# Quarter pieces of MLP work, later weight casts, and DMA transposes in the last layer of an eight-core encoder

## The edit

MLP pieces are issued in quarters of two matmuls, at a quarter of a position each; the evacuation steps of ScalarE and others stay one per piece, at 0.76 behind its start. Score matmuls run three ahead of the probability matmuls instead of two. The casts of a slot start at position 15 and not at 0.5, and only 24 MLP slabs of the first item are cast on the way in; the other eight are cast DRAM to DRAM behind the gate and output steps of the first mixer. VectorE's memset that masks the spatial weights, with its wait for their load, moves from the start of a layer to ahead of its first layer norm. For the four items of the last layer (k > 13) the normed tokens go to hnM by a DMA transpose on SyncE's queue, and VectorE multiplies by the gain in place; TensorE's transposes of them are left out.

```diff
 
+DIRECT = 24
 CASTS = [44, 44, 58, 72, 88, 99, 110, 122, 133, 145, 152, 159, 167, 176]
...
     for j in range(32):
-        out.append((j, ("up", k, j)))
-        out.append((j + 1.05, ("sqr", k, j)))
+        out += [(j + 0.25 * q, ("up2", k, j, q)) for q in range(4)]
+        out += [(j + 0.76, ("up", k, j)), (j + 1.05, ("sqr", k, j))]
     for hf in range(2):
...
                 at = 32 + 16 * hf + 4 * s + t
-                out.append((at, ("down", k, hf, s, t)))
+                out += [(at + 0.25 * q, ("down2", k, hf, s, t, q)) for q in range(4)]
+                out.append((at + 0.76, ("down", k, hf, s, t)))
                 if s == 3:
-                    out.append((at + 0.1, ("fsq", k, hf, t)))
+                    out.append((at + 0.8, ("fsq", k, hf, t)))
     return out
...
         x.append((("k", k, 0), 0.6))
-    x += [(("S", k, 0), 0.3), (("S", k, 1), 0.3)]
+    x += [(("S", k, 0), 0.3), (("S", k, 1), 0.3), (("S", k, 2), 0.3)]
     if l == 2:
...
                 x.append((("k", k, p + 1), 0.3))
-        if n + 2 < 80:
-            x.append((("S", k, n + 2), 0.7 if n % 5 else 0.9))
+        if n + 3 < 80:
+            x.append((("S", k, n + 3), 0.7 if n % 5 else 0.9))
         x.append((("V", k, n), 0.2))
...
     kind, k = step[0], step[1] if len(step) > 1 else None
-    if kind == "up":
+    if kind == "up2":
         return "m", k, [step[2] // 2]
-    if kind == "down":
-        return "m", k, [16 + step[2] * 8 + 2 * step[3] + i for i in range(2)]
+    if kind == "down2":
+        return "m", k, [16 + step[2] * 8 + 2 * step[3] + step[5] // 2]
     names = {"v": lambda: [("v", 2 * step[2] + i) for i in range(2)], "u": lambda: [("u", step[2] // 2)],
...
     own = range(CASTS[slot], CASTS[slot + 1]) if slot + 1 < len(CASTS) else range(0)
-    return [(0.5 + 63 * (i + 0.5) / len(own), ("cast", n)) for i, n in enumerate(own)]
+    return [(15.0 + 48.0 * (i + 0.5) / len(own), ("cast", n)) for i, n in enumerate(own)]
 
...
     for (ring, k, place), n in begun.items():
-        if k == 0:
+        if k == 0 and (ring == "x" or place < DIRECT):
             early.setdefault(next(i for i, st in enumerate(raw) if slabs_of(st)[:2] == (ring, k) and place in slabs_of(st)[2]), []).append((ring + "st", n))
...
         plan += [("mld", n) for n in {("v", 0, 1, 3): (2,), ("u", 0, 5): (3,), ("u", 0, 7): (4, 5)}.get(step, ())]
+        if step[0] in ("gmul", "out") and step[1] == 0:
+            plan.append(("cast", 12 + DIRECT + step[2] + (4 if step[0] == "out" else 0)))
     return plan, uses, begun
...
 
-        c_w = {b: sem(f"cast{b}") for b in range(11, len(SLABS) // 4)}
+        c_w = {b: sem(f"cast{b}") for b in range(9, len(SLABS) // 4)}
         m_slot = [sem(f"mslot_in{i}") for i in range(MRING)]
...
         m_turn = [sem(f"turn{t}") for t in range(4)]
+        m_over = [sem(f"over{t}") for t in range(4)]
 
...
 
-        direct = {ring: sum(1 for k, _ in USES[ring] if k == 0) for ring in "mx"}
+        direct = {"m": DIRECT, "x": len(mixer_slabs(0))}
 
...
                         sp.wait_ge(m_kept[n % MRING], 16 * ((n - MRING) // MRING + 1))
-                    if k == 1:
+                    if k == 1 and place < DIRECT:
                         sp.wait_ge(m_kept[place % MRING], 16 * (place // MRING + 1))
...
                     sp.dma_start(out=VPp[b].rearrange("p w d -> p (w d)"), in_=v_d[g - 1, :, p, :]).then_inc(m_va[b], 16)
+                if kind == "tr" and step[1] == "n" and step[2] > 13:
+                    _, ph, k, t = step
+                    sp.wait_ge(*a_hs.at(ph, k, t))
+                    sp.wait_ge(*p_up.at(k - 1, 31))
+                    sp.dma_start_transpose(out=hnM[:, :, tcol(t)], in_=hs[HSN[ph, k, t] % NHS][:, :]).then_inc(m_over[t], 16)
                 if kind == "turn":
...
                 kind = step[0]
-                if kind in ("up", "down"):
-                    piece = (p_up if kind == "up" else p_down), step[1:]
                 if kind == "mld" and step[1] < direct["m"]:
...
                     pool.dma_start(out=bsz[0:1, :], in_=bs_d[l:l + 1, :]).then_inc(m_bs, 16)
+                if kind in ("up", "down", "gate", "out"):
+                    piece = {"up": p_up, "down": p_down, "gate": p_gate, "out": p_out}[kind], step[1:]
                 if kind == "cast":
...
                     pe.wait_ge(*d_set.at("start"))
-                if kind == "up":
-                    _, k, j = step
-                    if j == 0:
+                if kind == "up2":
+                    _, k, j, q = step
+                    if j == 0 and q == 0:
                         for t in range(4):
...
                     w = mslab(k, j // 2)[:, :].rearrange("p (kc n) -> p kc n", kc=8)
-                    claim(upbank[k, j], (a_relu, (k, j)))
-                    i = mm8(bank(upbank[k, j]), lambda kc: w[:, kc, tcol(j % 2)], lambda kc: hnM[:, kc, :])
-                    i.then_inc(*p_up.tick(k, j))
-                if kind == "down":
-                    _, k, hf, s, t = step
+                    if q == 0:
+                        claim(upbank[k, j], (a_relu, (k, j)))
+                    for kc in (2 * q, 2 * q + 1):
+                        i = pe.matmul(bank(upbank[k, j]), lhsT=w[:, kc, tcol(j % 2)], rhs=hnM[:, kc, :], start=(kc == 0), stop=(kc == 7))
+                    if q == 3:
+                        i.then_inc(*p_up.tick(k, j))
+                if kind == "down2":
+                    _, k, hf, s, t, q = step
                     b = MLP_BANKS[t]
-                    if s == 0:
+                    if s == 0 and q == 0:
                         claim(b, *([(d_copy, (k, t))] if hf == 0 else [(d_fin, (k, t))]))
-                    for jj in range(8):
+                    for jj in (2 * q, 2 * q + 1):
                         j = 8 * s + jj
...
                         i = pe.matmul(bank(b), lhsT=hidT[:, j, tcol(t)], rhs=w[:, jj % 4, :], start=(j == 0), stop=(j == 31))
-                    i.then_inc(*p_down.tick(k, hf, s, t))
-                if kind == "tr":
+                    if q == 3:
+                        i.then_inc(*p_down.tick(k, hf, s, t))
+                if kind == "tr" and (step[1] == "x" or step[2] < 14):
                     _, ph, k, t = step
...
                         prior = next(e for e, i in HSN.items() if i == n - NHS)
-                        act.wait_ge(*p_tr.at(*prior))
+                        if prior[0] == "n" and prior[1] > 13:
+                            act.wait_ge(m_over[prior[2]], 16 * (prior[1] - 13))
+                        else:
+                            act.wait_ge(*p_tr.at(*prior))
                     r = cols(ph, t)[:, 2:3]
...
                     dve.wait_ge(m_gT, 16)
-                if kind == "ws":
+                if kind == "ln" and step[2] == 0 and where(step[1])[1] == 0:
                     l = where(step[1])[0]
...
 
-                    dve.wait_ge(*p_tr.at(ph, k, t))
-                    if ph == "n":
+                    if ph == "x" or k < 14:
+                        dve.wait_ge(*p_tr.at(ph, k, t))
+                    if ph == "n" and k > 13:
+                        hT = hnM[:, :, tcol(t)]
+                        dve.wait_ge(m_over[t], 16 * (k - 13))
+                        i = dve.tensor_tensor(out=hT, in0=hT, in1=gain((l * 4 + 2) * 8), op=ALU.mult)
+                    elif ph == "n":
                         if k:
```

## The computation

```python
def gmlp_spatial_gating(h, w_in, ln_g, ln_b, w_s, b_s, w_out):
    uv = jax.nn.gelu(h @ w_in)
    u, v = jnp.split(uv, 2, axis=-1)
    v = layer_norm(v, ln_g, ln_b)
    ...
    return (u * gate) @ w_out

def sq_relu_mlp(h, w_up, w_down):
    return jnp.square(jax.nn.relu(h @ w_up)) @ w_down

def reference(...):
    for layer in range(4):
        if layer < 2:
            m = gmlp_spatial_gating(rms_norm(h, g[0]), ...)
        else:
            # each 64-frame chunk attends to itself and the 8 before it;
            # one K/V from the stream after layer 1, learned bias, softmax
            m = chunk_band_attention(rms_norm(h, g[0]), ...)
        h = h + rms_norm(m, g[1])
        f = sq_relu_mlp(rms_norm(h, g[2]), w_up[layer], w_down[layer])
        h = h + rms_norm(f, g[3])
    return h
```

## Where the time went without the edit

| what | value |
|---|---|
| median of 3 runs | 3809.78 us |
| profiled execution | 3768.3 us |
| its span on the slowest core | 3766.7 us (cores 3719.3 to 3766.7 us) |
| TensorE matmuls busy | 3212.2 us (85%) |
| VectorE / ScalarE busy | 1822.5 us (48%) / 1419.8 us (38%) |
| mean granted TensorE clock of that core | 0.966 |
| idle of TensorE before tr, for hs, 180 to 1900 us | 139.7 us in 30 waits, longest 17.5 us |
| the same, 1900 to 2900 us / 2900 to 3700 us | 33.9 us in 21 / 12.5 us in 19 |
| idle of TensorE for weight slabs, 180 to 1900 us | 10.7 + 3.5 us |
| DMA transposes actT<-U (32), median to landing | 3.3 us |
| exp on ScalarE, mean of 640 | 630 ns |
| weight casts w_half<-w (132), 512 KB, median to landing | 7.7 us |

### Its profile

How to read it: one execution, slowest core, us unless ns; L and a number is a source line. 1 busy time by engine, 2 the same in 40 slices (tenths; PEclk the granted TensorE clock), 3 DMA queues, 4 the chain that set the end, 5 groups by cost and what they waited for, 6 DMA issues and landing times.

```text
span 3766.7 us, 59722 instructions; the slowest of 8 cores (3719.3 to 3766.7 us)
## 1 busy us (share of the span) xinstructions
PE 3212.2 (85%) x17968; PEld 1528.2 (41%) x17968; DVE 1822.5 (48%) x4408; ACT 1419.8 (38%) x2399; POOL 90.2 (2%) x184
## 2 busy tenths in 40 slices
PE   3598989898989898989888878888897888879798
PEld 1243434343434443444344344443444444444443
DVE  3434444444444444444355455554656565565651
ACT  2223333323232323232453443534535354444531
POOL 0000000000000000000000000000000000000000
PEclk9799999999999999999999999999999999999999
DMA  7699676879585867676745757548575463646443
GB/s 145 168 214 238 189 191 180 212 184 223 166 208 162 218 179 207 173 206 188 232 150 162 212 152 215 166 143 222 163 195 180 133 216 113 225 146 209 139 146 123
DMA packets 223715, 686.44 MB, mean 182 GB/s; under 512 B 56688, under 2 KB 82544, under 8 KB 220784
## 3 DMA queue, kind: packets, MB, share of 16 engines
q1 hardware_dynamic: 212496, 589.80, 49.3%
q0 software_dynamic: 10912, 92.81, 15.7%
HBM read 695.55 MB, written 140.59 MB: 222 GB/s over the span
## 4 chain that ended last, share of the span: by engine, by line
PE 66%; DMA 14%; ACT 7%; issue 6%; DVE 6%; DVEq 0%; SPq 0%; ACTq 0%; POOL 0%; POOLq 0%
PE PS L663 38%; PE PS L690 21%; DMA h_kept<-h 5%; DMA h<-h_kept 4%; ACT U L904 3%; DVE U L1089 3%; ACT hs L837 2%; PE PS L778 2%; PE PS L698 2%; PE PS L799 2%; DMA h<-x 2%; ACT junk L810 1%; DMA w_half<-mslot 1%; DMA mslot<-w 1%; DMA U<-wsT 1%
## 5 line engine op out<-in xcount | busy, mean ns | idle before, releaser
L663 PE MATMUL PS<-hnM,mslot 128*128 128x512 bf16 x4608 | 1075.5, 389 | 12.6 <-DMA mslot<-w_half 10.7
L690 PE MATMUL PS<-mslot,hidT 128*128 128x512 bf16 x4608 | 1056.3, 380 | 3.5 <-DMA mslot<-w 3.5
L663 PEld LDWEIGHTS PS<-hnM,mslot 128*128 128x128 bf16 x4608 | 455.1, 100 | 558.1 <-issue 63.2
L690 PEld LDWEIGHTS PS<-mslot,hidT 128*128 128x128 bf16 x4608 | 444.9, 98 | 507.7 <-issue 13.7
L1089 DVE TENSOR_TENSOR U<-PS,U 128x512 f32<-128x512 f32 (+3 forms) x1024 | 453.4, 485 | 230.4 <-PE PS L778 179.9
L860 ACT ACTIVATE rtmp<-PS 128x512 bf16<-128x512 f32 x576 | 342.7, 595 | 522.6 <-PE PS L663 501.8
L904 ACT ACTIVATE U<-U 128x512 bf16<-128x512 f32 x640 | 400.7, 630 | 340.4 <-DVE U L1089 326.0
L1026 DVE TENSOR_TENSOR hidT<-rtmp 128x512 bf16<-128x512 bf16 x576 | 236.0, 422 | 339.1 <-ACT rtmp L860 335.1
L663 PE MATMUL PS<-xslot,actT 128*128 128x512 bf16 x1472 | 336.8, 384 | 24.5 <-DMA xslot<-w 19.0
L799 PE MATMUL PS<-U 128*128 128x65 bf16 x2560 | 181.4, 194 | 205.9 <-ACT U L904 170.2
L810 ACT ACTIVATE junk<-PS 128x512 bf16<-128x512 f32 (+1 forms) x216 | 159.5, 738 | 519.6 <-PE PS L690 297.9
(11 more groups left out here) (67 smaller groups left out, 1934.8 us busy)
## 6 DMA issues: line engine op xcount, KB each, us to landing
mslot<-w_half SPq DMA_DIRECT2D x544, 512.0 KB, 5.4
xslot<-w_half SPq DMA_DIRECT2D x212, 512.0 KB, 6.1
w_half<-w POOLq DMA_DIRECT2D x132, 512.0 KB, 7.7
U<-rb SPq DMA_DIRECT2D x64, 640.0 KB, 5.5
h_kept<-h SPq DMA_DIRECT2D x56, 512.0 KB, 12.4
h<-h_kept SPq DMA_DIRECT2D x56, 512.0 KB, 10.1
mslot<-w POOLq DMA_DIRECT2D x32, 512.0 KB, 11.2
w_half<-mslot SPq DMA_DIRECT2D x32, 512.0 KB, 13.3
```

The source lines that it names most:

```text
L663: i = pe.matmul(out, lhsT=lhs(kc), rhs=rhs(kc), start=(kc == 0), stop=(kc == 7))
L690: i = pe.matmul(bank(b), lhsT=hidT[:, j, tcol(t)], rhs=w[:, jj % 4, :], start=(j == 0), stop=(j == 31))
```

## Timing with the edit

Faster: a run takes 8.6% less time than it did.

The changed kernel takes 3471 us (runs of 3470.41, 3471.01 and 3472.92 us). Against the runs of the kernel before, 3782.75 and 3809.78 us, the ratio is 0.9144 with a 95% interval of 0.9067 to 0.9222: 8.6% faster. Executions in which one die ran at a lower clock are left out of every time given here.

What follows compares the result with a forecast made beforehand. TensorE was taken to bound the kernel, with about 550 us idle. Opening 12, stream 70, attention 85 and DMA transposes 13, less 10 for packed casts, make 170 us: 3810 - 170 = 3640 us, range 3530 to 3750 us.

Steps and rivals of the forecast that it cites:

- its two large terms: Gains counted in the stream's waits, 70 us of about 170, and in attention, 85 us of 203.
- TensorE sets the time and its idle time is the stake: Whole kernel: TensorE busy for 3212 of 3766.7 us; what can be won is its idle time, about 550 us.
- Casts that share the queues with the stream's store and load lengthen the wait for the norm: Waits before the transposes: without early casts, store and load shorten by a quarter to a third; 70 us back.
- ScalarE's order (no relu ahead of ready norm work): Stream's waits: ScalarE no longer takes a relu ahead of ready norm work; counted within the 70 us.
- Quarters and the score lead give back 85 us of 203 in attention: Waits before probability matmuls: quarters spread whole pieces of 1.73 us, three scores run ahead; 85 us back.
- The opening gains 12 us: Kernel start: moving the mask's memset starts first projections some 20 us sooner; slab ring takes part back; 12 us.
- DMA transposes save 13 us: Last layer: 16 transpose groups leave TensorE, with up to 12.5 us of waits; landings of 3.3 us; 13 us saved.
- Packed casts cost 10 us: MLP slots: casts packed into 48 positions cost perhaps 10 us, with slab traffic changing little.
- a starved weight ring: MLP slots: packed casts cost 15 us in each of twelve, giving 3890 us; slower by over 2%, chance 0.03.

## Looking back

### Why the way was right and the size was not

The kernel went from about 3796 us (two runs, 3782.75 and 3809.78) to 3471 us, ratio 0.9144. (A slot, below, is the time of one item's MLP; slots 1 to 8 hold gMLP mixers, 9 to 12 the attention of layer 2, 13 to 16 that of the last layer.) The main cause is the later start of the weight casts: with the casts of a slot put back to its beginning, and everything else of the change kept, the kernel took 3627 us, 156 us more. Second is the grain of TensorE's MLP work: with whole pieces of eight matmuls it took about 3585 us, 114 us more. The forecast was 3640 us from a sum of 170 us, with 3530 us as the lower end of its range, which the time undercut by 59 us; the sum missed mainly in its two large terms, and most in the one for the stream's store and load.

**TensorE sets the time and its idle time is the stake: right.** Its idle time (span less busy time) fell by 221 us, from 554.5 to 333.8, and its busy time by 77, in which the clock has a part, the transposes left out of it, and the records that are missing. The forecast said nothing of the clock. In the eight gMLP slots of the kernel before the mean granted clock was 0.96 of 2.4 GHz while each slot had 12 to 20 us of waits for the scaled tokens, and 1.00 in the changed kernel with 2 to 4 us of them; with the casts early again it was 0.96 again. The mean hides two levels: in slot 4 the granted clock was 0.50 from 914.2 to 931.1 us, during and just behind a wait of 16.1 us before the transposes, and 1.00 from there to 1095 us. The Trainium skill ("TensorE: Matmul & The Clock Gate", "What's actually happening") says that a gate sets the array's clock to half or full rate by how busy it has been lately; the trace agrees with 0.50 there and 1.00 behind it. For the price: slots 1 to 8 shrank by 115 us, TensorE's recorded waits in them by about 101 (133 to 32); the clock is in the remaining 14. TensorE's busy time there fell by as much for the same work, from 1296 to 1281 us (medians of the eight cores).

**Casts that share the queues with the stream's store and load lengthen the wait for the norm: right in mechanism, mis-sized.** The prediction took 70 us back of about 170, on the idea that store and load would both shorten by a quarter to a third. The store did (12.4 to 8.3 us at the median), the load by a tenth (10.1 to 9.1 us). The failed step is what that is worth: I took some 40% off the wait, near the share by which the transfers were to shorten. But a wait is what is left of a chain after the work that covers it. TensorE had other work for most of this chain. The load of slot 5 in the kernel before (start us, us, what), and TensorE's waits for the scaled tokens in slots 1 to 8, before and after (us in total, times, longest):

```profile
1082.18 17.90 DMA h<-h_kept
```

```profile
PE PS L698 <- ACT hs L837: 122.4, 24, 17.5
...
PE PS L712 <- ACT hs L854: 24.1, 38, 1.7
```

In slot 5 the load that the norm waited for (the second block's) landed 39.0 us into the slot before and 25.7 us after, and those 13 us took away nearly the whole wait of 14.7 us in that slot; in the eight gMLP slots it fell from 122.4 to 24.1 us. Undone alone, this part is worth 156 us, not 70. The Trainium skill ("DMA: Bandwidth & Descriptors", "Queues, rings and completion order") says that each DMA engine takes turns between the queue rows that have work, packet by packet; the trace agrees in that a cast issued beside the store, on another queue, goes with a store of 11.8 us, and 8.3 us without (medians of the kernels with early and late casts); the taking of turns itself no run here shows.

**ScalarE's order (no relu ahead of ready norm work) as part of that term: wrong.** With whole pieces, the relu early or late in ScalarE's order gave about 3585 us both times, and the gMLP slots, where this was to help, were longer with the late relu (by 16 us over slots 1 to 8, medians of the eight cores).

**Quarters and the score lead give back 85 us of 203 in attention: right in kind, too small in time.** The two waits before the probability matmuls, for exp and for O's normaliser, fell by 80 us, from 203.1 to 123.3, close to the 85. That is partly luck, since the time gained is larger: undoing the quarters alone costs 114 us. Nor does the recorded wait tell this size: in the last layer's four slots whole pieces cost 54.5 us, of which 31 are recorded waits of TensorE (125.5 against 94.7 us) and some 21 are longer busy time (714.9 us against 693.9 in the kernel with only the mask's memset put back, whose records are whole). Part of that is the clock: in these slots it was at the lower of its levels for 50 us with whole pieces, 38 of them busy, against 26 us, 20 of them busy, in that other kernel. If the busy time there runs at half pace, this makes about 9 us (an estimate). The rest I read as stalls hidden in matmul durations, since in the profile a matmul's duration (379 ns) is longer than its pace (216 ns) and a stall shorter than the difference isn't seen; that is argued, and no run shows it.

With quarters in place the lead of three is worth nothing over the whole kernel: with a lead of two and quarters the kernel took 3459 to 3468 us. With whole pieces it was probably worth something, but no run tried it. By subtraction: in the last layer's slots, where no casts run, the kernel with whole pieces took 843.0 us, though it has the DMA transposes, which cost 16 us; the kernel before took 847.4 us. The third score is the only other change in these slots, and about 20 us are left for it. In slots 9 to 12 the same two kernels took 977.0 and 1029.6 us, of which the later casts account for 37, and about 16 are left. The waits before the probability matmuls point the same way: 203.1 us before, 138.7 with whole pieces and a lead of three, 123.3 in the changed kernel.

**The opening gains 12 us: right in kind, somewhat small.** The first MLP matmul came 27 us earlier, of which the next slot, 6.8 us longer, takes some back. With the mask's memset put back alone it came at 165.8 instead of 139.7 us, and the kernel took 12 to 19 us more.

**DMA transposes save 13 us: wrong in sign.** With TensorE's transposes back in the last layer the kernel took 3452 to 3462 us, and that layer's four slots 773 instead of 788.5 us. The step that failed is "landing in 3.3 us each, they end before the MLP begins". That median was of the attention output's transposes in another place; here they landed in 3.0 to 9.0 us, and VectorE, in order, waited for 15 of the 16 landings (45.9 us in all) before going on to its next work, such as the next block's norm. So the last block came late, and TensorE waited up to 8.3 us at the start of an MLP.

**Packed casts cost 10 us: about right, if anything too much.** A slab's load went from 5.4 to 6.4 us at the median, and TensorE's waits for MLP slabs from 14.2 to 16.7 us. The rival that would have made the kernel slower, a starved weight ring, did not come about. Its price of 3890 us was also added up wrongly: with 15 us lost in each of twelve slots and the gains in the stream and in attention both gone, its own terms give 3975 us (3810 + 180 + 10 - 12 - 13); 3890 keeps the 85 us of attention.

One at a time, undoing the later casts, the quarters, the mask's place, the DMA transposes and the third score moves the time by 156, 114, about 16, -15 and -8 us, together about 263. The measured difference is 298 us between the two profiles. The remaining 35 us are about what the subtraction above leaves for the third score beside whole pieces (20 and 16 us): quarters and lead overlap, so that undoing either alone shows less than both gave. No run undoes both, so this stays argued, and the eight slabs of the first item that are now cast DRAM to DRAM were not tried alone.

### What to carry to other kernels

A wait is the tail of a chain that other work covers, so a shorter chain can remove nearly the whole wait: price such a change by the chain's length less its cover, not by a share of the wait. Background transfers belong where no transfer on the critical path runs; moving them by 15 of 64 positions in the list was worth 4% here. A DMA that replaces work of the bottleneck engine must be priced by its longest landing and by what the in-order engine that waits for it would otherwise be doing. A part that is worth nothing when it alone is undone may still have been worth something beside the old order of the other parts, so two parts that shorten one wait need a run with both undone.

### What the runs showed of the hardware that I had not expected

- VectorE's multiply by a broadcast fp32 gain took 1226 ns on 128 x 1024 bf16 from SBUF in place, and 1218 ns from PSUM: the source made a difference of 8 ns.
- SBUF to SBUF DMA transposes of 128 x 1024 bf16 landed in 3.0 to 9.0 us, median 3.7, beside other traffic on the queues.
- Waits of 12 to 20 us in each gMLP slot of 175 to 184 us went with a mean granted clock of 0.96; with waits of at most 1.7 us each for the scaled tokens it was 1.00, although the DMA share rose from 0.72 to 0.83.
